# RMSNorm's inverse roots on GpSimd by Newton steps instead of ScalarE's Ln and Exp, in a two-layer streaming encoder step

**Profile.** The page is one execution under the profiler, slowest core; times in us unless marked ns, Lnnn a source line. Parts: engine busy times, 40 slices in busy tenths (PEclk is TensorE's granted clock), DMA queues, the critical chain, the costliest instruction groups (busy, mean ns, idle before and its releaser), DMA issues.

```text
span 662.7 us, 9555 instructions; the slowest of 8 cores (658.1 to 662.7 us)
## 1 busy us (share of the span) xinstructions
PE 627.4 (95%) x2896; PEld 512.5 (77%) x2896; DVE 516.7 (78%) x475; ACT 477.4 (72%) x521; POOL 18.6 (3%) x42
## 2 busy tenths in 40 slices
PE   1968999999999999999999899999999999999996
PEld 1846888887787887888888688888778788788874
DVE  2664887888988378978797787888898837898885
ACT  3668777787777368767786877778787736877774
POOL 0000000010100010000000000000010000000000
PEclk9979999999999999999999899999999999999999
DMA  8999999999999759999999999999999966999990
GB/s 236 327 339 346 308 341 344 342 327 336 336 325 336 250 192 315 330 347 340 344 333 331 339 332 336 337 341 342 330 333 326 331 252 212 308 328 344 339 338 29
DMA packets 30144, 207.50 MB, mean 313 GB/s; under 512 B 3754, under 2 KB 3754, under 8 KB 5776
## 3 DMA queue, kind: packets, MB, share of 16 engines
q1 hardware_dynamic: 27760, 199.11, 88.8%
q0 software_dynamic: 2192, 7.72, 3.7%
q10 hardware_dynamic: 144, 0.06, 0.1%
HBM read 205.75 MB, written 1.12 MB: 312 GB/s over the span
## 4 chain that ended last, share of the span: by engine, by line
PE 76%; DMA 10%; ACT 5%; issue 4%; DVE 3%; SPq 1%; ACTq 0%; DVEq 0%
PE psum L832 23%; PE psum L835 23%; PE psum L841 22%; DMA raw<-in_weights 10%; PE psum L849 3%; PE psum L1002 2%; PE psum L989 2%; ACT w_hi L485 2%; ACT w_hi L480 1%; DVE w_lo L671 1%; ACT gate L554 1%; SPq L402 0%; ACT L554 0%; DVE u_rows L746 0%; DVE w_lo L676 0%
## 5 line engine op out<-in xcount | busy, mean ns | idle before, releaser
L671 DVE TENSOR_TENSOR w_lo<-raw,w_hi 128x2048 fp32r<-128x2048 f32 x172 | 389.5, 2284 | 12.9 <-ACT w_hi L485 12.7
L485 ACT ACTIVATE w_hi<-raw 128x2048 fp32r<-128x2048 f32 x172 | 327.9, 1916 | 56.8 <-PE psum L841 30.9
L832 PE MATMUL psum<-w_hi,x_hi 128*128 128x512 f32 x448 | 182.6, 408 | 1.1 <-ACT gate L592 0.9
L835 PE MATMUL psum<-w_hi,x_lo 128*128 128x512 f32 x448 | 177.6, 397 | 0.0
L841 PE MATMUL psum<-w_lo,x_hi 128*128 128x512 f32 x448 | 121.1, 392 | 0.3 <-DVE w_lo L671 0.3
L832 PEld LDWEIGHTS psum<-w_hi,x_hi 128*128 128x128 f32 x448 | 85.7, 191 | 21.7 <-issue 5.0
L841 PEld LDWEIGHTS psum<-w_lo,x_hi 128*128 128x128 f32 x448 | 84.9, 190 | 18.8 <-issue 0.7
L835 PEld LDWEIGHTS psum<-w_hi,x_lo 128*128 128x128 f32 x448 | 85.9, 192 | 16.4
L832 PE MATMUL psum<-w_hi,y_hi 128*128 128x512 f32 x240 | 94.9, 395 | 0.5 <-DVE y_lo L676 0.2
L835 PE MATMUL psum<-w_hi,y_lo 128*128 128x512 f32 x240 | 93.6, 390 | 0.0
L841 PE MATMUL psum<-w_lo,y_hi 128*128 128x512 f32 x240 | 74.0, 389 | 0.0
(11 more groups left out here) (106 smaller groups left out, 406.3 us busy)
## 6 DMA issues: line engine op xcount, KB each, us to landing
raw<-in_weights SPq DMA_DIRECT2D x188, 1024.0 KB, 9.6
cache_t<-in_cache_k_t POOLq DMA_DIRECT2D x2, 1024.0 KB, 11.7
rows_in<-in_cache_v POOLq DMA_DIRECT2D x2, 1024.0 KB, 14.4
rows_in<-in_mem_t SPq DMA_DIRECT2D x2, 512.0 KB, 9.9
cache_t<-in_mem POOLq DMA_DIRECT2D x1, 1024.0 KB, 15.1
pool_w<-in_pool_w POOLq DMA_DIRECT2D x2, 256.0 KB, 7.5
keys_t<-in_x_t SPq DMA_DIRECT2D x1, 448.0 KB, 13.9
x<-in_x POOLq DMA_DIRECT2D x1, 448.0 KB, 10.2
```

Of the source, the lines that this page charges most:

```text
L485: last = act.activation(w_hi[:, i % N_SPLIT, :], raw[:, i % N_RAW, :], ACT.Copy)
L671: last = dve.tensor_tensor(w_lo[:, i % N_SPLIT, :], raw[:, i % N_RAW, :], w_hi[:, i % N_SPLIT, :].bitcast(f32), ALU.subtract)
L832: pe.matmul(out, a_hi, hi[:, cols], start=first, stop=False)
L835: pe.matmul(out, a_lo, hi[:, cols], start=False, stop=False)
```

**Timings so far.**

- median of 3 runs: 663.88 us (662.93 to 664.26)
- the profiled execution: 664.32 us, span of its slowest core 662.7 us
- spans of the 8 cores: 658.1 to 662.7 us
- TensorE (PE) busy: 627.4 us (95%)
- VectorE (DVE) busy: 516.7 us (78%)
- ScalarE (ACT) busy: 477.4 us (72%)
- GpSimd (POOL) busy: 18.6 us (3%), 42 instructions
- HBM read: 205.75 MB, 312 GB/s with the writes over the span

**Reference program.**

```python
def rms_norm(x, g):
    y = x * lax.rsqrt(jnp.mean(x * x, axis=-1, keepdims=True) + EPS)
    return y * g

def swiglu_ffn(h, w_in, w_out):
    g, u = jnp.split(h @ w_in, 2, axis=-1)
    return (jax.nn.silu(g) * u) @ w_out

def layer(x, l, conv_prefix, pool_prefix, pos0, mk, mv):
    x = x + 0.5 * swiglu_ffn(rms_norm(x, ffn_norm[l, 0]), ffn_w_in[l, 0], ffn_w_out[l, 0])
    mix, conv_state, pool_state = token_mix(rms_norm(x, mix_norm[l]), conv_prefix, pool_prefix, pos0,
                                            mix_w_in[l], conv_w[l], pool_w[l], pool_scale[l], mix_w_out[l])
    x = x + mix
    x = x + cross_attend(rms_norm(x, xattn_norm[l]), mk, mv, xattn_wq[l], xattn_wo[l])   # softmax over 256 memory tokens
    x = x + 0.5 * swiglu_ffn(rms_norm(x, ffn_norm[l, 1]), ffn_w_in[l, 1], ffn_w_out[l, 1])
    return x, conv_state, pool_state
# mk, mv = split(rms_norm(mem, mem_norm[l]) @ xattn_wkv[l]); a last rms_norm(x, final_norm) behind layer DEPTH - 1
```

**Change tried.** The root of the first eight norms of x and of the norm of `mem` is made on GpSimd: mean plus eps, minus half of it, a first guess from the bits of the float (a multiply and an add on the integer view), then three Newton steps of four instructions, each instruction waiting on the one before by a semaphore. The roots stand at given places between GpSimd's transfers. ScalarE keeps the square with its sum, and the final norm's root. Its table is set by small activations that stand ahead of the need: Silu at the start, Exp behind the last gate of each layer's first FFN, Silu again behind the softmax's last exponential, and Ln behind the last gate of all. No wait of ScalarE on its own sum of squares is left in the norm.

```diff
--- before.py
+++ after.py
@@ -242,7 +242,7 @@
 
 
 def program(nc, d):
-    f32, f32r = mybir.dt.float32, mybir.dt.float32r
+    f32, f32r, i32 = mybir.dt.float32, mybir.dt.float32r, mybir.dt.int32
     ALU, ACT, AX = mybir.AluOpType, mybir.ActivationFunctionType, mybir.AxisListType
 
     ctx = ExitStack()
@@ -291,6 +291,7 @@
         x_t = keys_t[:, 0:4, :].rearrange("p k m -> p (k m)")[:, 0:KC * R].rearrange("p (k t) -> p k t", t=R)
         preload = sb("preload", [P, 1])
         real_rstd = sb("real_rstd", [P, DEPTH])
+        root_v, root_h, root_t = sb("root_v", [P, MT]), sb("root_h", [P, MT]), sb("root_t", [P, MT])
         ss, rstd = sb("ss", [P, BLOCKS + 2]), sb("rstd", [P, BLOCKS + 1])
         mem_ss, mem_rstd = sb("mem_ss", [P, MT]), sb("mem_rstd", [P, MT])
         eps = sb("eps", [P, 1])
@@ -345,7 +346,7 @@
         acc_done, x_done = sem("acc_done"), sem("x_done")
         kv_done, kv_read = sem("kv_done"), sem("kv_read")
         ss_done, rstd_ready = sem("ss_done"), sem("rstd_ready")
-        eps_made, log_done = sem("eps_made"), sem("log_done")
+        eps_made, log_done, root_step = sem("eps_made"), sem("log_done"), sem("root_step")
         mem_hi, mem_split, mem_rstd_ready = sem("mem_hi"), sem("mem_split"), sem("mem_rstd_ready")
         mem_rows_loaded, mem_squared, x_t_loaded = sem("mem_rows_loaded"), sem("mem_squared"), sem("x_t_loaded")
         x_in_hi, x_in_split, first_hi, first_lo = sem("x_in_hi"), sem("x_in_split"), sem("first_hi"), sem("first_lo")
@@ -414,11 +415,47 @@
             for rows_t in (x_hi, x_lo, y_hi, y_lo):
                 pool.memset(rows_t[:, :, R:RC].bitcast(f32), 0.0).then_inc(pads_made, 1)
 
+            steps = [0]
+
+            def after(inst):
+
+                steps[0] += 1
+                inst.then_inc(root_step, 1)
+                pool.wait_ge(root_step, steps[0])
+
+            def inverse_root(out, sums, root_ready):
+
+                rows, cols = out.shape[0], out.shape[1]
+                v, h, t = (a[0:rows, 0:cols] for a in (root_v, root_h, root_t))
+                after(pool.tensor_scalar(v, sums, 1.0 / D, EPS, ALU.mult, ALU.add))
+                after(pool.tensor_scalar(h, v, -0.5, None, ALU.mult))
+                after(pool.tensor_scalar(out.bitcast(i32), v.bitcast(i32), -0.5, float(0x5F3759DF), ALU.mult, ALU.add))
+                for n in range(3):
+                    after(pool.tensor_tensor(t, out, h, ALU.mult))
+                    after(pool.tensor_tensor(t, t, out, ALU.mult))
+                    after(pool.tensor_scalar(t, t, 1.5, None, ALU.add))
+                    last = pool.tensor_tensor(out, out, t, ALU.mult)
+                    if n < 2:
+                        after(last)
+                last.then_inc(root_ready, 1)
+
+            def root_of_x(v):
+
+                pool.wait_ge(ss_done, v + 1)
+                inverse_root(rstd[0:R, v:v + 1], ss[0:R, v:v + 1], rstd_ready)
+
+            def root_of_mem():
+
+                pool.wait_ge(mem_squared, MT)
+                inverse_root(mem_rstd[:, :], mem_ss[:, :], mem_rstd_ready)
+
             pool.wait_ge(mem_split, 2)
             pool.dma_start(x[0:R, :], d["x"]).then_inc(x_loaded, 16)
             pool.dma_start(ident, d["mats"][:, MAT_ID:MAT_ID + P]).then_inc(ident_loaded, 16)
+            root_of_x(0)
             pool.wait_ge(group_done, group_value("in", 0, 0))
             pool.dma_start(mem_rows, d["mem"].rearrange("(i p) e -> p i e", p=P)).then_inc(mem_rows_loaded, 16)
+            root_of_mem()
             pool.wait_ge(group_done, group_value("in", 0, NJ - 1))
             pool.dma_start(mats[:, MAT_POOL:N_MAT], d["mats"][:, MAT_POOL:N_MAT]).then_inc(mats_loaded, 16)
             for l in range(DEPTH):
@@ -426,6 +463,7 @@
                 if l:
 
                     pool.wait_ge(turned, turn_value("pool_w", l - 1))
+                    root_of_x(b)
                 pool.dma_start(pool_w[:, :, :], d["pool_w"][l].rearrange("g c f -> c g f")).then_inc(pool_w_loaded, 16)
                 pool.dma_start(p_rows[R:POOL_ROWS, :], d["state_pool"][l]).then_inc(p_state_loaded, 16)
                 pool.dma_start(u_rows[MAIN_END:DEC0, :], d["state_conv"][l]).then_inc(u_state_loaded, 16)
@@ -433,6 +471,7 @@
                 pool.dma_start(d["mem_k"][l], kv[0:OUT_ROWS, 0, :]).then_inc(kv_sent, 16)
 
                 pool.wait_ge(mats_loaded, 16)
+                root_of_x(b + 1)
                 pool.wait_ge(rstd_ready, b + 2)
                 pool.tensor_tensor(real_rstd[0:R, l:l + 1], rstd[0:R, b + 1:b + 2], mats[0:R, MAT_REAL:MAT_REAL + 1],
                                    ALU.mult).then_inc(real_ready, 1)
@@ -451,12 +490,14 @@
 
                 pool.wait_ge(turned, turn_value("turn_x", b + 2, 0))
                 pool.dma_start(cache_t[:, :, :], d["cache_k_t"][l]).then_inc(keys_loaded, 16)
+                root_of_x(b + 2)
                 pool.wait_ge(turned, turn_value("turn_q", l, 0))
                 pool.dma_start(rows_in[:, :, :], d["cache_v"][l].rearrange("(i p) e -> p i e", p=P)).then_inc(values_loaded, 16)
                 pool.wait_ge(kv_read, kv_value(l, 3))
                 pool.dma_start(d["mem_v"][l], kv[0:OUT_ROWS, 0, :]).then_inc(kv_sent, 16)
 
-                pool.wait_ge(turned, turn_value("o", l, 1))
+                root_of_x(b + 3)
+            pool.wait_ge(turned, turn_value("o", DEPTH - 1, 1))
             pool.dma_start(final_gain[0:R, :], d["final_norm"].partition_broadcast(R)).then_inc(gain_loaded, 16)
             pool.wait_ge(kv_sent, 32 * DEPTH)
             pool.wait_ge(state_sent, 64 * DEPTH)
@@ -465,7 +506,7 @@
         def _(act):
             act.dma_start(par[:, :], d["par"]).then_inc(par_loaded, 16)
             act.wait_ge(eps_made, 1)
-            act.activation(preload[:, :], eps[:, :], ACT.Copy)
+            act.activation(preload[:, :], eps[:, :], ACT.Silu)
             act.wait_ge(par_loaded, 16)
 
             def split(i):
@@ -507,8 +548,6 @@
                 if v == 1:
                     act.wait_ge(mem_squared, MT)
                 act.activation(square[0:R, :], x[0:R, :], ACT.Square, accum_out=ss[0:R, v:v + 1]).then_inc(ss_done, 1)
-                act.wait_ge(ss_done, v + 1)
-                inverse_root(rstd[0:R, v:v + 1], ss[0:R, v:v + 1], rstd_ready)
 
             units = 0
             for place, step in enumerate(PLAN):
@@ -543,8 +582,6 @@
                         act.wait_ge(mem_squared, m) if m else act.wait_ge(ss_done, 1)
                         act.activation(square[:, :], mem_rows[:, m, :], ACT.Square,
                                        accum_out=mem_ss[:, m:m + 1]).then_inc(mem_squared, 1)
-                    act.wait_ge(mem_squared, MT)
-                    inverse_root(mem_rstd[:, :], mem_ss[:, :], mem_rstd_ready)
                 elif kind == "in" and step[3]:
                     f, j = step[1:3]
                     g = GROUP_OF["in", f, j]
@@ -553,7 +590,10 @@
                     act.wait_ge(rstd_ready, v + 1)
                     act.activation(gate[0:R, j % 2, :], group_bank(g)[0:R, 0:HB], ACT.Silu,
                                    scale=rstd[0:R, v:v + 1]).then_inc(group_act, 1)
-                    if f == 2 * DEPTH - 1 and j == NJ - 1:
+                    if j == NJ - 1 and f % 2 == 0:
+
+                        act.activation(preload[:, :], eps[:, :], ACT.Exp)
+                    elif j == NJ - 1 and f == 2 * DEPTH - 1:
 
                         act.activation(preload[:, :], eps[:, :], ACT.Ln)
                 elif kind == "turn_h":
@@ -612,6 +652,9 @@
                         e = 2 * half + c
                         act.activation(qp[0:R, e * HD:(e + 1) * HD], group_bank(g)[0:R, c * NMEM:(c + 1) * NMEM], ACT.Exp,
                                        bias=neg_max[0:R, e:e + 1], accum_out=p_sum[0:R, e:e + 1]).then_inc(group_act, 1)
+                    if half:
+
+                        act.activation(preload[:, :], eps[:, :], ACT.Silu)
                 elif kind == "o":
                     half = step[2]
                     act.activation(y_hi[:, 4 * half:4 * half + 4, 0:R], out, ACT.Copy).then_inc(turn_act, 1)
```

**Predicted.** TensorE, busy for 627.4 of 662.7 us, was taken as the bound, so only its stalls and lost clock could be won; -3, -2.5, +1 and +1.5 gave about -3 us: 661.0 us, between 656.0 and 669.5.

**Effect.** Run time went up by 7.3%.

The kernel became slower: 1.0728 times the kernel before, with a 95% interval of 1.0705 to 1.0752. In time that is 711.3 and 713.2 us against 662.9 to 664.3 us. The forecast was 661 us, between 656.0 and 669.5.

The account below looks back on a forecast made before the run.

Parts of the forecast that it names:

- The length of the chain: Fifteen dependent GpSimd instructions at each norm, 0.26 us each plus an estimated 0.1 us per wait: about 5.3 us.
- The room for the chain: Layer 0's second half-step norm leaves 5.66 us, so the chain just fits; 0.5 us lost at each mixer.
- The gain of the tables: Gates' stalls at 63.66 and 370.17 us, held by ScalarE's table loads, shrink: 2.5 to 3 us and 3 us won.
- loads moved elsewhere: Exp and Silu loads at the ends of two FFNs and behind the scores cost 1 to 2 us in all.
- The other side: Steps cost 0.5 us, chain 7.5 us; six norms delay ScalarE and TensorE about 2 us each: 669 us; slower 0.31.

**Why the prediction was wrong.**

**The main cause.** The prediction said slightly faster, 661 us, and the kernel became 7.3% slower. GpSimd's small instructions that read SBUF stand still while VectorE subtracts two SBUF tiles. VectorE makes the low half of every weight unit with such a subtraction of 2.28 us, one behind the other, and just behind each norm's sum of squares one to three of them are under way. With the chain replaced by fifteen memsets, which only write, the kernel took 1.0135 times the time before, 678.0 to 679.5 us on a chip on which the kernel before takes 668 to 671. With steps that read one column each it took 1.0739, 711.9 to 715.3 us on a chip on which the kernel before takes 663 to 665, and there the changed kernel took 1.0736. On the first of these chips a kernel with the full chain, but with the transfer of the memory rows put ahead of the first one, took 709.3 to 711.4 us.

So 32 to 35 of the 49 us, about 5% of the time (by the ratios 5 to 6 points), are this hold, together with what follows from it: the roots come 4 to 6 us later than from an unheld chain of 5 us, ScalarE waits for them with the rounding of the next weights behind it in its queue, TensorE stalls for 4.3 to 6.6 us at each of eight norms (the first of them cost 4.75 us before as well), and then runs for some microseconds at half clock.

Of the rest, about 5 us came with an unheld chain (1.0135 against 1.006 with no chain) and about 4 us were there with no chain at all; what is left, some 5 to 8 us, is of the size of the 5 us by which the kernel before differs between the chips.

The Trainium skill says the same of the two engines, in "SBUF — State Buffer", section "Who interferes with whom": a VectorE instruction with two SBUF inputs contends with a GpSimd instruction that reads SBUF, and not with one that only writes it. The runs agree on both halves: of 126 memsets none took over 0.209 us, and of 126 reading steps the longest took 4.84 us. In "SBUF: two separate sides" of the same page the Trainium skill tells this as a lock that the first to start holds for its whole instruction. The traces agree in part: many held steps ended with the subtraction beside them, but with one Newton step instead of three one step stood for 6.68 us, through three subtractions that ran back to back.

**The length of the chain.** The prediction put a step at 0.26 us and 0.1 us of waiting, and fifteen of them at 5.3 us. Undisturbed, a step is 0.19 us and 0.15 us, 0.34 in all, so the term was right for an idle VectorE. The step of the prediction that failed is that this was also the length beside a busy one. Measured at the norms of x the chain took 8.9 to 10.8 us. After the change the eight chains' 120 instructions sum to 60.9 us of busy time, where 0.2 us each would be 24; the 37 us between are the hold, 4.6 us for each norm (instruction, number, busy us, mean ns):

```profile
L430 POOL TENSOR_SCALAR root_v<-ss 112x1 f32<-112x1 f32 x8 | 18.9, 2363 | 260.5 <-ACT qp L550 260.5
L431 POOL TENSOR_SCALAR root_h<-root_v 112x1 f32<-112x1 f32 x8 | 9.2, 1156 | 1.3 <-POOL root_v L430 1.3
L435 POOL TENSOR_TENSOR root_t<-root_t,rstd 112x1 f32<-112x1 f32 x24 | 7.9, 330 | 3.5 <-POOL root_t L434 0.2
L432 POOL TENSOR_SCALAR rstd<-root_v 112x1 int32<-112x1 int32 x8 | 7.7, 967 | 1.2 <-POOL root_h L431 1.2
...
L437 POOL TENSOR_TENSOR rstd<-rstd,root_t 112x1 f32<-112x1 f32 x24 | 5.1, 214 | 3.6
```

The hold falls on the first instructions (mean 2.36 and 1.16 us) and hardly on the last (0.21 us). Later steps run free because the kernel has stopped: VectorE has no rounded weights left to subtract while ScalarE waits for the root. The chain runs at full speed only once it has become the bottleneck. At the two attention norms one subtraction of 2.28 us is followed by eight of 0.75 us in a row, and beside these the third to the tenth step took 0.43 to 0.53 us each.

Nor is it that the first instructions behind a long wait are slow by themselves. The chain for `mem` began behind a wait of 16.9 us; its first step took 0.18 us, and the eighth, with two subtractions beside it, 4.56 us:

```profile
62.35 0.18 POOL L430 TENSOR_SCALAR root_v<-mem_ss 128x2 f32<-128x2 f32 x1 [16.86 <-ACT qp L583]
...
64.90 4.56 POOL L434 TENSOR_TENSOR root_t<-mem_rstd,root_h 128x2 f32<-128x2 f32 x1
64.92 4.48 DVE L714 TENSOR_TENSOR w_lo<-raw,w_hi 128x2048 fp32r<-128x2048 f32 x2
```

**The sign that was in the trace before.** In the trace of the kernel before, GpSimd's multiply for the mixer took 0.26 us, and the prediction took this as the cost of a step. Beside it stood a subtraction:

```profile
157.18 2.28 DVE L671 TENSOR_TENSOR w_lo<-raw,w_hi 128x2048 fp32r<-128x2048 f32 x1
159.25 0.26 POOL L437 TENSOR_TENSOR real_rstd<-rstd,mats 112x1 f32<-112x1 f32 x1 [18.32 <-ACT rstd L501]
```

It was issued 0.21 us before the subtraction's end at 159.46 and ended 0.05 us behind it. At layer 1's mixer it fell in the same place (474.14, the subtraction ending at 474.35), so both samples were short because of where they fell. After the change, behind a full chain, the same multiply ran free in 0.19 us, and behind a chain of memsets it stood for 3.08 us.

**The room for the chain.** The prediction gave the chain 5.66 us from the sum of squares to the first use, at the second FFN of layer 0. That was read rightly. A chain that is not held nearly fits: with one of memsets, 4.6 us long, the kernel took 1.0135 against 1.006 with no chain, about 5 us. A part of that may be the mixer norms, whose extra multiply was held and behind which TensorE still stalled for 3.9 us in all. A chain of unheld reading steps would be 5.2 us long; what its extra 0.6 us would cost at each norm was not measured.

**The gain of the tables.** The prediction took off 5.5 us for two stalls that the table loads caused, and added 1 to 2 us for loads moved elsewhere. With no chain the kernel took 1.006 times the time before, so on that chip there was no gain at all, and these terms failed too. Both stalls did go, but TensorE then stalled behind roundings that waited for the weights. On that one chip ScalarE's wait for weights was 21.4 us with the full chain at 710 us (its memory rows put ahead), 71.4 us with one Newton step at 684 us, 98.6 us with memsets at 678 us and 105.2 us with no chain at 674 us. This shows that the transfers come close behind as the next limit. That they took up the whole gain of the tables is not shown, since the kernel before had no profile on that chip, and what the moved loads cost by themselves was not measured either.

**The other side.** The prediction named the right direction as its strongest rival, a longer step, but at 0.5 us for each and 2 us for each norm, 669 us. The mean step was 0.6 to 0.7 us, and the stalls at the norms were 4.3 to 6.6 us. The rival had the path right, from the longer chain through ScalarE's queue to TensorE, but not what makes a step long. It mentioned the fall of the clock without a price; TensorE's busy time, for the same 2896 matmuls, rose by 14.2 us of the 48.9.

**A smaller part.** The transfer of the memory rows was queued on GpSimd behind the first root and was issued at 44.7 instead of 36.0 us. With it put ahead again the kernel took 709.3 to 711.4 us, 1.061 of the kernel before, against 711.3 to 713.2 us, 1.0728, on another chip. The times say some 2 us and the ratios 8, so its size stays open. In that trace a stall of 3.39 us at 65 us was gone, and the stalls at the first norm and at `mem` were 0.6 and 0.3 us longer.

**What to carry to other kernels.**

Before work is moved to an idle GpSimd, look at what VectorE runs at that place: if it is a stream of instructions with two SBUF inputs, each small GpSimd instruction that reads SBUF can wait for one of them or for several, so price a dependent chain there by VectorE's instructions and not by its own. A helper engine that is busy for 13% of the span can still set the end, if a queue of the busy engines stands behind its result. Before a stall that is to go is counted at its length, look at the next limit, here the stream of the weights: with the chain taken out two stalls of 2.2 and 2.1 us went, and the kernel was no faster than before.

**What the runs showed of the hardware.**

- A GpSimd instruction that reads one or two columns took 0.18 to 0.23 us and followed the one before it through a semaphore at about 0.34 us. Such an instruction took 2.0 to 2.4 us beside one VectorE subtraction of 2.28 us, 4.4 to 4.8 us beside two, and 6.68 us beside three back to back, ending 0.06 us behind the last. Beside subtractions of 0.75 us it took 0.43 to 0.53 us.
- GpSimd memsets of 128 columns took 0.20 to 0.21 us beside the same subtractions, 126 of 126.
- VectorE did not pay: its subtractions took 2.28 us on average before and after the change.
- After a stall of 6.3 us TensorE's granted clock was 0.50 (1.2 GHz) for 5.2 us, and then 1.00 again.
